# One kernel for two networks: the seams of the second network's layers rearranged

## The diff under test

- `project_and_close` takes the place of the last projection of attention and of the block behind it, and `Close` is also called at the end of the recurrent mixer. ACT squares each product in its PSUM bank; DVE writes the product times the norm's gain to `u`; the update of `h` is one operation for each half row. `h` itself, not normed, is turned and evicted with the next gain. The eight products of attention go row tile by row tile, and the first tile is turned before the last product.
- `square_ffn` so reads rows without their root. Its output is the square of a linear function of them, so the missing factor cancels in the norm behind it, up to the epsilon, which is scaled by the squared mean (`stat[:, 3]`).
- `square_ffn` itself squares each half row as it is made, updates `h`, and then either norms and turns it, with 14 fillers ahead of the first tile and 2 ahead of the second, or stores four half rows.

```diff
+class Close:
...
+    def vector(self, dve, gain, taken):
...
+        m, h, stat = self.m, self.m.h, self.stat
+        dve.wait_ge(m.gain_loaded.sem, m.gain_loaded.at(16))
+        for n, (p, t) in enumerate(self.jobs):
+            dve.wait_ge(m.squares_summed.sem, m.squares_summed.at(n + 1))
+            if n == self.last_of[t]:
+                dve.tensor_reduce(stat[:, 0, t:t + 1], self.part[:, t, :], AX_X, ALU.add).then_inc(self.reduced.sem, 1)
+            dve.tensor_tensor(self.place(n), self.bank(n), m.gain_row[:, p * 256:(p + 1) * 256], ALU.mult).then_inc(m.evac_dve.sem, 1)
+            if n != self.last_of[t]:
+                continue
+            dve.wait_ge(m.evac_dve.sem, m.evac_dve.at(taken + n + 1))
+            dve.wait_ge(m.rstd_ready.sem, m.rstd_ready.at(t + 1))
+            for half in range(2):
+                at = slice(half * 512, (half + 1) * 512)
+                dve.scalar_tensor_tensor(h[:, t, at], self.rows[:, t, at], stat[:, 2, t:t + 1], h[:, t, at], ALU.mult, ALU.add).then_inc(self.updated.sem, 1)
+        for c in (0, 1, 4, 5):
+            dve.wait_ge(m.turned.sem, m.turned.at(self.turned_before + c // 4 + 1))
+            dve.tensor_scalar(m.xT[:, c, :], self.turned_cols(c), m.col(gain, c), None, ALU.mult)
...
+    def scalar(self, act, gain):
+        m = self.m
+        for n, (p, t) in enumerate(self.jobs):
+            act.wait_ge(m.product_done.sem, m.product_done.at(n + 1))
+            if n:
+                act.wait_ge(m.squares_summed.sem, m.squares_summed.at(n))
+            act.activation(self.junk[:], self.bank(n), ACT.Square, accum_out=self.part[:, t, p:p + 1]).then_inc(m.squares_summed.sem, 1)
+        for c in (2, 3, 6, 7):
+            act.wait_ge(m.turned.sem, m.turned.at(self.turned_before + c // 4 + 1))
+            act.activation(m.xT[:, c, :], self.turned_cols(c), ACT.Copy, scale=m.col(gain, c))
...
+    def gpsimd(self, pool):
+        m, stat = self.m, self.stat
+        for t in range(TT):
+            pool.wait_ge(self.reduced.sem, self.reduced.at(t + 1))
+            pool.tensor_scalar(stat[:, 1, t:t + 1], stat[:, 0, t:t + 1], 1.0 / D, EPS, ALU.mult, ALU.add).then_inc(m.pool_step.sem, 1)
+            pool.wait_ge(m.pool_step.sem, m.pool_step.at(t + 1))
+            pool.tensor_tensor(stat[:, 2, t:t + 1], stat[:, 1, t:t + 1], m.neg_half[:, 0:1], ALU.pow).then_inc(m.rstd_ready.sem, 1)
...
+    def turn(self, pe, t, half):
+        m = self.m
+        pe.wait_ge(self.updated.sem, self.updated.at(2 * t + half + 1))
+        for c in range(4 * half, 4 * half + 4):
+            last = pe.transpose(self.turned_cols(c)[:, t * P:(t + 1) * P], m.h[:, t, c * P:(c + 1) * P], m.ident[:])
+        return last
...
+    def tensor(self, pe, taken, first=0):
+        m, n = self.m, self.free_job
+        for t in range(first, TT):
+            if t == TT - 1:
+                pe.wait_ge(m.evac_dve.sem, m.evac_dve.at(taken + n + 1))
+                bank = self.bank(n)
+                for _ in range(4):
+                    pe.matmul(bank, m.ident[:], m.cols[:, 0:2, :].rearrange("p a s -> p (a s)"), start=True, stop=True)
+            for half in range(2):
+                last = self.turn(pe, t, half)
+                if t == TT - 1:
+                    last.then_inc(m.turned.sem, 1)
...
                                  for c in range(KC)], dst[:, t, p * width:(p + 1) * width], add))
...
+        jobs = [(p, t) for t in range(TT) for p in range(4)]
+        for n, (p, t) in enumerate(jobs):
+            run.used_at[first + p] = self.product_done.at(n + 1)
+        ps = self.ps
...
+                @block.tensor
+                def _(pe):
+                    for n, (p, t) in enumerate(jobs):
+                        if t == 0:
+                            pe.wait_ge(self.piece_loaded[(run.first + first + p) % RING], run.value[first + p])
+                        w = run.place(first + p)
+                        for c in range(KC):
+                            mm = pe.matmul(ps[:, n, 0:256], x[:, c, t * P:(t + 1) * P], w[:, c, :], start=(c == 0), stop=(c == KC - 1))
+                        mm.then_inc(self.product_done.sem, 1)
+                        if n == 6:
+                            close.turn(pe, 0, 0)
+                            close.turn(pe, 0, 1)
+                    close.tensor(pe, 0, 1)
...
+    def square_ffn(self, plan, next_run, early, dst, turn_gain=None, also=None):
...
+            HALVES = [(0, 0), (0, 1), (1, 1), (1, 0)]
...
+                    if turn_gain is None:
+                        out = self.out.rearrange("a (t p) d -> p (a t) d", p=P)
+                        for t in range(TT):
+                            for half in range(2):
+                                sp.wait_ge(updated.sem, updated.at(2 * t + half + 1))
+                                sp.dma_start(half_of(out, t, half), half_of(h, t, half)).then_inc(self.out_stored.sem, 16)
+                        sp.wait_ge(self.out_stored.sem, self.out_stored.at(16 * 2 * TT))
...
+                def _(act):
+                    for t in range(TT):
+                        self.square_rows(act, dst[:, t, :], h[:, t, :], stat, t)
+                    junk = S[1][:, 0:2].rearrange("p k a s -> p (k a s)")
+                    for i, (t, half) in enumerate(HALVES):
+                        act.wait_ge(halves_made.sem, halves_made.at(i + 1))
+                        act.wait_ge(squares_summed.sem, squares_summed.at(TT + i))
+                        act.activation(junk[:, 0:512], half_of(dst, t, half), ACT.Square, accum_out=part[:, t, half:half + 1]).then_inc(squares_summed.sem, 1)
+                    if turn_gain is not None:
+                        for t in range(TT):
+                            act.wait_ge(updated.sem, updated.at(2 * t + 2))
+                            act.wait_ge(squares_summed.sem, squares_summed.at(3 * TT + t))
+                            act.activation(junk, h[:, t, :], ACT.Square, accum_out=late_stat[:, 0, t:t + 1]).then_inc(squares_summed.sem, 1)
+                        self.take_turned_scalar(act, turn_gain, xT)
...
+                    pool.wait_ge(squares_summed.sem, squares_summed.at(TT))
+                    pool.tensor_scalar(stat[:, 1, :], stat[:, 0, :], 1.0 / D, EPS, ALU.mult, ALU.add).then_inc(pool_step.sem, 1)
+                    pool.wait_ge(pool_step.sem, pool_step.at(1))
+                    pool.tensor_scalar(stat[:, 2, :], stat[:, 1, :], EPS, 1.0, ALU.mult, ALU.mult).then_inc(pool_step.sem, 1)
+                    pool.wait_ge(pool_step.sem, pool_step.at(2))
+                    pool.tensor_tensor(stat[:, 3, :], stat[:, 2, :], stat[:, 1, :], ALU.mult).then_inc(pool_step.sem, 1)
+                    for t in range(TT):
+                        pool.wait_ge(sums_of_halves.sem, sums_of_halves.at(2 * t + 2))
+                        pool.tensor_tensor(late_stat[:, 2, t:t + 1], late_stat[:, 1, t:t + 1], self.neg_half[:, 0:1], ALU.pow).then_inc(rstd_ready.sem, 1)
+                    if turn_gain is not None:
+                        for t in range(TT):
+                            pool.wait_ge(squares_summed.sem, squares_summed.at(3 * TT + t + 1))
+                            pool.tensor_scalar(stat[:, 1, t:t + 1], late_stat[:, 0, t:t + 1], 1.0 / D, EPS, ALU.mult, ALU.add).then_inc(pool_step.sem, 1)
+                            pool.wait_ge(pool_step.sem, pool_step.at(3 + t + 1))
+                            pool.tensor_tensor(stat[:, 2, t:t + 1], stat[:, 1, t:t + 1], self.neg_half[:, 0:1], ALU.pow).then_inc(rstd_ready.sem, 1)
...
+                    if turn_gain is not None:
+                        pe.wait_ge(halves_made.sem, halves_made.at(2))
+                        self.keep_running(pe, 14, 2)
+                        self.turn_scaled(pe, dst, 2)
...
+                    halves = [half_of(dst, t, half) for t in range(TT) for half in range(2)]
...
                     linked(dve.tensor_copy(one, P1), base + 1)
                     tt(U2, one, P6, ALU.add).then_inc(step.sem, 1)
-                    linked(tt(halves[0], one, P2, ALU.add), base + 2)
-                    linked(tt(U3, U2, P7, ALU.add), base + 4)
+                    dve.wait_ge(squares_summed.sem, squares_summed.at(TT))
+                    tt(halves[0], one, P2, ALU.add).then_inc(halves_made.sem, 1)
+                    dve.wait_ge(step.sem, step.at(base + 2))
+                    linked(tt(U3, U2, P7, ALU.add), base + 3)
                     dve.wait_ge(down_done.sem, down_done.at(n))
-                    tt(U4, U2, P5, ALU.add).then_inc(step.sem, 1)
-                    linked(tt(halves[3], U3, P5, ALU.add), base + 5)
-                    tt(halves[1], U4, P3, ALU.add)
-                    tt(halves[2], U3, P4, ALU.add)
+                    linked(tt(U4, U2, P5, ALU.add), base + 4)
+                    tt(halves[1], U4, P3, ALU.add).then_inc(halves_made.sem, 1)
+                    tt(halves[3], U3, P5, ALU.add).then_inc(halves_made.sem, 1)
```

(128 more changed lines are left out.)

## What the kernel has to compute

```python
def rms_norm(x, g):
    y = x * lax.rsqrt(jnp.mean(x * x, axis=-1, keepdims=True) + NORM_EPS)
    return y * g

def second_block(x, ...):
    h = x
    for layer in range(DEPTH):
        g = norm_g[layer]
        u = rms_norm(h, g[0])
        u = attention_mixer(u, ...) if layer % 2 == 0 else rwkv7_mixer(u, ...)
        h = h + rms_norm(u, g[1])
        u = rms_norm(h, g[2])
        u = jnp.square(jax.nn.relu(u @ mlp_w1[layer])) @ mlp_w2[layer]
        h = h + rms_norm(u, g[3])
    return h
```

## Where the time went without the edit

| | before |
|---|---|
| time, median of 3 | 2665.17 us (2661.04 to 2665.31) |
| the profiled execution: time, span | 2667.19 us, 2665.5 us |
| PE busy | 2534.2 us (95%) |
| DVE, ACT, POOL busy | 1021.6, 446.2, 159.1 us |
| granted TensorE clock, mean | 0.989 |

### Profiler output for the unedited kernel

One profiled execution on the slowest core, in us unless ns is written; L12 is line 12 of the kernel. 1 busy time (PEld: TensorE's weight loads), 2 busy tenths in 40 slices (PEclk: granted clock), 3 DMA queues, 4 the chain that ended last, 5 costly groups with the idle time before them and its releaser, 6 DMA issues. The chain is left out here.

```text
span 2665.5 us, 79426 instructions
## 1 busy us (share of the span) xinstructions
PE 2534.2 (95%) x35777; PEld 2155.3 (81%) x35777; DVE 1021.6 (38%) x2479; ACT 446.2 (17%) x1023; POOL 159.1 (6%) x211
## 2 busy tenths in 40 slices
PE   8999999999979999999999999899999999999997
PEld 6888878788879989999989898667768677877675
DVE  4611544461120010110110102457672577865666
ACT  2101100210122322000000001410000545542000
POOL 0100000010013222000000000000000000001000
PEclk9999999999989999999999999999999999999999
DMA  7534454654569999999999997325643000020452
GB/s 229 160 127 127 159 169 136 173 162 136 194 245 407 408 407 406 374 408 407 407 407 408 407 408 236 119 95 190 227 152 127 3 7 7 7 68 25 165 179 97
DMA packets 289847, 571.34 MB, mean 214 GB/s; under 512 B 17630, under 2 KB 180452, under 8 KB 289716
## 3 DMA queue, kind: packets, MB, share of 16 engines
q1 hardware_dynamic: 289716, 569.49, 58.7%
HBM read 568.37 MB, written 5.28 MB: 215 GB/s over the span
## 5 line engine op out<-in xcount | busy, mean ns | idle before, releaser
L2346 PE MATMUL ps<-xg,ring 128*64 128x80 f32 x14336 | 511.0, 233 | 4.5 <-issue 1.4
L2346 PEld LDWEIGHTS ps<-xg,ring 128*64 128x64 f32 x14336 | 501.8, 137 | 11.7 <-DMA ring<-in_moe_w_up_dram 5.7
L2467 DVE TENSOR_TENSOR hidden<-acted,ps 128x320 f32<-128x320 f32 x64 | 28.6, 446 | 666.1 <-PE ps L2346 666.1
L2362 PE MATMUL ps<-hidden,expert_down 128*64 128x80 f32 x7168 | 258.3, 233 | 12.0 <-DMA expert_down<-in_moe_w_down_dram 4.9
L2362 PEld LDWEIGHTS ps<-hidden,expert_down 128*64 128x64 f32 x7168 | 251.5, 137 | 16.6 <-issue 8.9
L663 PE MATMUL ps<-xT,ring 128*128 128x256 f32 (+1 forms) x848 | 193.6, 389 | 7.5 <-PEq L637 4.5
L663 PE MATMUL ps<-ring,xT 128*128 128x256 f32 (+1 forms) x928 | 192.7, 369 | 4.7 <-PEq L1370 2.0
L663 PEld LDWEIGHTS ps<-ring,xT 128*128 128x128 f32 x928 | 168.6, 190 | 28.3 <-issue 7.1
L663 PEld LDWEIGHTS ps<-xT,ring 128*128 128x128 f32 (+1 forms) x848 | 158.8, 189 | 39.5 <-issue 12.1
L1780 PEld LDWEIGHTS ps<-xT,ring 128*128 128x128 f32 x720 | 86.6, 192 | 19.9 <-DVE made L1895 12.7
L2404 ACT ACTIVATE ring<-second 128x1792 f32<-128x1792 f32 x44 | 74.7, 1699 | 151.0 <-PE ps L2346 150.8
(11 more groups left out here) (496 smaller groups left out, 3709.9 us busy)
## 6 DMA issues: line engine op xcount, KB each, us to landing
expert_down<-in_moe_w_down_dram SPq DMA_DIRECT2D x96, 1024.0 KB, 17.0
ring<-in_moe_w_gate_dram SPq DMA_DIRECT2D x84, 896.0 KB, 16.2
ring<-in_moe_w_up_dram SPq DMA_DIRECT2D x84, 896.0 KB, 16.6
ring<-in_mlp_w_dram SPq DMA_DIRECT2D x64, 1024.0 KB, 5.6
second<-in_moe_w_gate_dram SPq DMA_DIRECT2D x22, 1792.0 KB, 14.7
second<-in_moe_w_up_dram SPq DMA_DIRECT2D x22, 1792.0 KB, 16.1
ring<-in_w_xkv_dram SPq DMA_DIRECT2D x16, 1024.0 KB, 5.3
expert_down<-in_moe_w_down_dram SPq DMA_DIRECT2D x32, 512.0 KB, 16.4
```

The source lines that it names most:

```text
L2346: mm = pe.matmul(bank[b][o:o + HEAD, at, :], w[:, c, f * P + o:f * P + o + HEAD], xg[:, p * E_STEP + c, :], start=(p == 0 and c == 0 and a ...
L2362: mm = pe.matmul(yT[c // 4][o:o + HEAD, c % 4, :], w[:, j, c * P + o:c * P + o + HEAD], hidden[:, f, :], start=False, stop=False, skip_gro ...
L2467: dve.tensor_tensor(hidden[:, part, :], acted[:, part, :], src, ALU.mult).then_inc(hidden_ready, 1)
```

## Measured

Faster: a run takes 0.81% less time than it did.

The changed kernel takes 2641.36 us in the median of 4 runs (2640.74 to 2644.5), against 2664.3 us for the kernel before beside it (2661.04 to 2665.31): a ratio of 0.9919, 95% interval 0.9905 to 0.9934, or 22.9 us less. The profiled execution has a span of 2640.0 us against 2665.5 us, 25.5 us less.

What follows compares the result with a forecast made beforehand. At four seams TensorE has no products left and a serial chain over VectorE, ScalarE and GpSimd sets the time. Gains 7.6 + 8.4 + 3.7 less 3.5 make 16.2 us, so 2649.0 us, range 2643.5 to 2654.5.

Steps and rivals of the forecast that it cites:

- First seam: Attention to first feed-forward: chain behind the last product about 5.3 us instead of 14.0, eight transposes moved between products; gain 7.6.
- third seam: Recurrent mixer to last feed-forward: built like the seam after attention, 14.0 us as well; gain 8.4 us.
- End: After the last feed-forward: h updated about 1.9 us sooner, a last quarter store landing about 1.8 us quicker; gain 3.7.
- Second seam: First feed-forward to recurrent mixer: fourteen fillers, 12.4 us, and two more make TensorE late for ready rows; loss about 3.5.
- the rest of the program is untouched, so shorter seams shorten the span almost one for one: Whole kernel: only the four seams change, so their net gain of 16.2 us passes almost fully to the span.
- the four terms: Gains and loss at the three seams and the end: 7.6 + 8.4 + 3.7 - 3.5 = 16.2 us.
- a way to slower: Behind shortened seams: clock at half speed some 10 us in three stages, giving about 2672 us; chance of slower 0.02.

## Afterwards

### Why the forecast had the right sign and too small a size

The main cause of the measured gain is that the dependent chains between the stages became shorter: 7.9 us at attention's seam, 8.6 us at the recurrent mixer's and 4.7 us at the end, less 2.7 us that the seam behind the first feed-forward became longer, 18.5 us by the traces. With the two mixers' seams alone the kernel took 2643.39 us against 2662.48, 19.1 us less; with the feed-forward's closing alone 2659.91, 2.6 us less.

- First seam (attention to feed-forward), forecast 7.6 us, measured 7.9; third seam (recurrent mixer to feed-forward), forecast 8.4, measured 8.6. The chain behind the last product was priced operation by operation at about 5.3 us (the terms add up to 5.2) and lasted 5.2 and 5.4. Right; the 8.4 has no working of its own, 14.0 less 5.3 would be 8.7.
- End, forecast 3.7 us, measured 4.7. The updates of `h` came 2.5 us sooner, not 1.9, and the last store landed 2.2 us quicker, not 1.8. Mechanism right, size a fifth short.
- Second seam (feed-forward to recurrent mixer), forecast a loss of 3.5 us since fourteen fillers outlast the rows, measured 2.7. The fillers took 12.28 us at full clock and the second tile's rows had been ready for 5 us when it was turned. With nine fillers and none in between the seam shrank from 21.39 to 16.55 us.
- The step that failed is "the rest of the program is untouched, so shorter seams shorten the span almost one for one". The time came out 7.6 us below the forecast: 2.3 us because the four terms, as measured, sum to 18.5 us instead of 16.2; 0.9 us because the forecast started from 2665.17 us and the kernel before took 2664.3 beside the change; and 4.4 us (22.9 - 18.5) outside the seams. The first two alone would leave 2645.8 us, inside the range. The stage behind the third seam changed with it: the last feed-forward took 200.3 us before and 195.0 after, and 195.0 and 194.9 in the two further traces with short seams and their fillers, against 199.9, 195.9 and 196.7 in three with a long seam. Averaged over the four long ones that is some 3.2 us.
- Part of that is TensorE's clock. In two traces of the kernel before, the granted clock behind the third seam was 0.83 for 10 us, that is partly at the lower of its two levels, 1.2 instead of 2.4 GHz, and the first 32 products took 8.8 us; behind every short seam with fillers it was 1.00 and they took 7.14. Without the four fillers, the short seams as long as ever, the clock fell to 0.71 and 0.83, the products took 9.98 and 8.83 us, and the kernel took 2645.21 us, by the ratios 4 us more than the change, with intervals that overlap: in that trace the fillers, not the length alone, hold the clock. By the Trainium skill (TensorE: Matmul & The Clock Gate, "The HAM clock gate") the throttled state is the default and activity releases it; these traces agree, as just told, where the fillers were left out. The forecast had this effect only as a way to slower; the change's fillers kept it away. The 2672 us of that way do not come out of its terms either: three stretches of 10 us at half speed cost 15 us, which from 2649.0 makes 2664, and the largest single cost that a run showed was 2.8 us.
- The rest of the last feed-forward's gain is waits of TensorE for sums that VectorE joins: 2.4 us before, 2.3 in the second trace of the kernel before, none after. They did not come with a fallen clock alone, for a stage at full clock behind a long seam had 1.4 us of them, and another 0.7. They came from late weights: in the eight traces each of the 14 such waits stands 6 us behind a wait of VectorE of 1.8 us or more for a weight transfer, and no wait of VectorE that was shorter brought one; with the change the longest was 1.7 us. Why the weights landed later is not shown.
- Whether that carries all of the 4.4 us is open; 18.5 us lies inside the interval of the measured gain (17.6 to 25.3 us), so part of the miss can be scatter, and the scatter itself goes with the clock. Of 26 further runs of the kernel before, the 12 with a mean granted clock of 0.989 took 2664.5 us on average, the six with 0.991 took 2660.8. Against a line through those runs (1.6 us for each 0.001 of clock) the four runs of the change, at clocks of 0.989 to 0.992, lie 18.7 to 21.6 us lower, 19.8 on average. That is an estimate, with clocks known to 0.001 only; by it the seams explain all but 1.3 us of the gain at equal clock, and some 3 us of the 22.9 are the higher clock of the change's runs. A tenth filler in the long seams gave no faster kernel (1.0008, 0.9999 to 1.0018), but no higher mean clock either (0.9887 against 0.9892), so it does not speak against this.
- The recurrent mixer, the same code in every kernel, took 447.3 and 447.6 us in the two traces where its mean clock was 1.00 and 448.0 to 450.3 in the six where it was 0.99; the code ahead of the first seam ended between 1716.3 and 1725.3 us, for no cause that is shown. The range of 11 us left too little for that beside the terms' own errors; the runs of before alone spread over 4 us.

### What to carry to other kernels

Price a seam by its chain of dependent operations, from the last product to the next; such a sum held to 0.3 us here, and seams made apart added up. Then look at what TensorE does in the seam: idle time that costs nothing there can cost 1.7 to 2.8 us in the products behind it, and fillers that outlast the rows cost their whole excess. Where three runs of the same kernel spread over 4 us, a range has to carry that too; the mean granted clock of each run tells how much of a difference is the clock's.

### What the runs showed that was not expected

- The clock fell behind seams of 5 us: without their fillers TensorE idled once for 2.62 and once for 1.42 us ahead of the last transposes, and the mean granted clock of the 10 us behind was 0.71 and 0.83.
- Fewer fillers made the second seam 4.8 us shorter, and the clock behind it fell to 0.83, although TensorE waited only 0.45 us ahead of the last transposes and 1.52 us at the change of blocks.
- Two runs of the same code show seams equal to 0.05 us, while the stages between them differ by up to 0.8 us and the code ahead of the first by 1.4 us.
